# Eight apart instead of four apart: where the rows of an expert lie in its 64 partitions

## What was changed

`n` is a row's number within its expert, and the column of the constant is the partition, within the expert's 64, that the row gets. Before, rows 0 to 31 fill partitions 0 to 31 in steps of four (0, 4, ..., 28, 1, 5, ...) and rows 32 to 63 fill partitions 32 to 63 in the same way. After, rows go over all 64 partitions in steps of eight (0, 8, ..., 56, 1, 9, ...). Only the constant differs; the program is the same.

```diff
     n = np.arange(ROWS)
-    t[:, C_IOTA + 4 * (n % 8) + n // 8 % 4 + 32 * (n // 32)] = n
+    t[:, C_IOTA + 8 * (n % 8) + n // 8] = n
     return t
```

## The computation

```python
expert_id = g_idx * E_PER_GROUP + e_idx                 # two experts for each token
gates = jnp.sum(jax.nn.one_hot(expert_id, N_EXPERTS) * e_w[..., None], axis=1)
for e in range(N_EXPERTS):                              # 32 experts
    he = jax.nn.silu(xt @ w_gate[e]) * (xt @ w_up[e])   # 1024 -> 256
    out = out + gates[:, e:e + 1] * (he @ w_down[e])    # 256 -> 1024
```

## The kernel as it stood

| what | value |
|---|---|
| time, median of 3 runs | 668.96 us (668.07 to 669.53) |
| the profiled execution's own time | 670.55 us |
| its span | 668.6 us |
| its mean granted TensorE clock | 0.985 |
| PE busy | 589.4 us (88%) |
| DVE, ACT, POOL busy | 265.9, 152.9, 56.0 us |
| moved by DMA | 178.79 MB, 267 GB/s over the span |

### Its profile

One profiled execution on the slowest core, in us unless ns is written; L12 is line 12 of the kernel. 1 busy time (PEld: TensorE's weight loads), 2 busy tenths in 40 slices (PEclk: granted clock), 3 DMA queues, 4 the chain that ended last, 5 costly groups with the idle time before them and its releaser, 6 DMA issues.

```text
span 668.6 us, 9881 instructions
## 1 busy us (share of the span) xinstructions
PE 589.4 (88%) x3973; PEld 351.1 (53%) x3973; DVE 265.9 (40%) x494; ACT 152.9 (23%) x316; POOL 56.0 (8%) x79
## 2 busy tenths in 40 slices
PE   0899999999999999999999989989998997777874
PEld 0766565655855455554444676454554554444431
DVE  1513999999444324420533462110111100000156
ACT  3311000011234445532222441121111111110152
POOL 6000000100000000000000011111221121110001
PEclk9999999999799899999999999999999999999997
DMA  9999956000003974006412548999999999999788
GB/s 328 346 370 395 411 216 252 3 12 1 1 1 140 403 293 180 1 0 249 191 77 86 219 162 347 420 424 424 424 422 424 424 421 425 423 424 426 328 343 257
DMA packets 48648, 178.79 MB, mean 267 GB/s; under 512 B 5444, under 2 KB 11941, under 8 KB 36298
## 3 DMA queue, kind: packets, MB, share of 16 engines
q1 hardware_dynamic: 41296, 164.31, 61.3%
q0 software_dynamic: 6016, 12.10, 5.4%
q10 hardware_dynamic: 1274, 1.52, 0.6%
HBM read 163.31 MB, written 21.78 MB: 277 GB/s over the span
## 4 chain that ended last, share of the span: by engine, by line
PE 67%; DMA 17%; issue 4%; ACT 3%; PEld 3%; SPq 2%; DVE 2%; ACTq 1%; PEldq 0%; DVEq 0%; POOLq 0%
PE ps L1963 12%; PE ps L1576 12%; DMA arena<-in_w_down 11%; PE ps L1830 10%; PE ps L1979 7%; PE ps L1581 5%; PE ps L1577 3%; PE ps L1789 3%; PE ps L1822 3%; DMA arena<-in_w_ada 2%; PE ps L1594 2%; DMA x<-in_x_sample 2%; DMA arena<-y_d 2%; PE ps L1776 2%; PE ps L1793 2%
## 5 line engine op out<-in xcount | busy, mean ns | idle before, releaser
L1963 PE MATMUL ps<-arena 128*64 128x256 f32 x992 | 111.2, 380 | 12.1 <-DMA arena<-in_w_up 5.6
L1576 PE MATMUL ps<-arena 128*128 128x512 f32 x200 | 103.1, 597 | 0.8 <-issue 0.6
L1963 PEld LDWEIGHTS ps<-arena 128*64 128x64 f32 x992 | 72.9, 137 | 53.6 <-issue 14.4
L1190 DVE SCALAR_TENSOR_TENSOR arena<-arena 128x655 f32<-128x655 f32 x116 | 94.8, 897 | 0.4 <-issue 0.2
L1979 PE MATMUL ps<-arena 128*64 128x512 f32 x256 | 58.5, 598 | 16.1 <-ACT arena L1030 11.7
L1830 PE MATMUL ps<-arena 128*128 128x512 f32 x160 | 69.7, 594 | 1.9 <-DVE arena L1308 1.0
L1581 PE MATMUL ps<-cst,arena 128*128 128x128 f32 (+2 forms) x349 | 52.3, 299 | 20.0 <-DVE arena L1129 17.6
L1577 PEld LDWEIGHTS ps<-arena 128*128 128x128 f32 x200 | 38.0, 190 | 47.8 <-issue 47.8
L1581 PEld LDWEIGHTS ps<-cst,arena 128*128 128x128 f32 (+2 forms) x349 | 44.9, 181 | 30.3 <-issue 27.5
L1830 PEld LDWEIGHTS ps<-arena 128*128 128x128 f32 x160 | 30.0, 190 | 38.1 <-issue 37.0
L1495 DVE TENSOR_TENSOR arena<-arena,ps 128x256 f32<-128x256 f32 x16 | 6.7, 421 | 108.6 <-ACT arena L1059 108.6
(11 more groups left out here) (284 smaller groups left out, 598.2 us busy)
## 6 DMA issues: line engine op xcount, KB each, us to landing
arena<-in_w_up SPq DMA_DIRECT2D x15, 2048.0 KB, 30.1
arena<-in_w_down SPq DMA_DIRECT2D x15, 2048.0 KB, 26.6
arena<-in_w_gate SPq DMA_DIRECT2D x14, 2048.0 KB, 26.2
arena<-in_w_ada SPq DMA_DIRECT2D x12, 2048.0 KB, 14.0
y_d<-arena SPq DMA_DIRECT2D x1, 5120.0 KB, 29.3
arena<-y_d SPq DMA_DIRECT2D x10, 512.0 KB, 9.1
arena<-in_w_out SPq DMA_DIRECT2D x1, 4096.0 KB, 13.7
arena<-ada_d SPq DMA_DIRECT2D x8, 512.0 KB, 7.2
```

Of the source, the lines that this page charges most:

```text
L1190: ins = dve.scalar_tensor_tensor(dst, src, w, dst, ALU.mult, ALU.add)
L1576: mm(pp(name)[:, 0:TS], lhs(k), rhs_s(k), start=k == 0, stop=k == steps - 1)
L1963: last = mm(ps[a:a + ROWS, s, n * FE:(n + 1) * FE], src[:, k, a:a + ROWS], w[:, j, k * FE:(k + 1) * FE], start=k == 0, stop=k == KD - 1)
```

## On the chip

Change in run time: +1.5%.

The kernel after the change takes 678.67 us (median of 4 runs, 676.90 to 680.56) beside 669.25 us for the kernel before (median of 4 runs): a ratio of 1.0149, 95% interval 1.0118 to 1.0181. It is slower by 9.4 us, in the range and 1.2 us above the predicted 677.5 us. The profiled execution took 676.90 us, with a span of 674.9 us and a mean granted clock of 0.98.

A forecast was written before the change was run, and what follows sets the result against it. The prediction took the weight stream on the DMA engines to bound the expert stage: 70 extra rows on a heavy engine, 11 to 14 us, less 4 us, add 7 to 10 us. It forecast 677.5 us, range 670 to 684.

The forecast's parts named there:

- What bounds the stage: End of the expert stage: set by the weight stream, waiting 33.87 us for the last w_down, all 16 DMA engines nearly full.
- Which engine gets a row: Gathers and scatters: partition picks the engine, four neighbours plus four 32 further; 5 rows each before, 8 or 2 after.
- The rival that the prediction named: Gathers and scatters: rows dealt to engines without regard to partition, nothing moves, 669 us; chance of the same time 0.11.
- The sum: Expert stage: 70 rows x 0.15 to 0.20 us, 11 to 14 us, less 4 us, gives 7 to 10 us.
- The first term: Heavy engine in the expert stage: 70 rows x 0.15 to 0.20 us, 11 to 14 us beyond the mean engine.
- The lead taken off: End of the weight stream before the change: the mean engine is early by 4 us, subtracted from the loss.
- the price of a row: Gathers and scatters: a 4 KB row costs 0.15 us of an engine by bandwidth, 0.20 us by the software queue's share.
- the count: Heavy engine in the expert stage: 36 extra rows for the gathers and 34 for the scatters, 70 rows, an estimate.
- The first gather: First gather on the chain, 4.26 us before the change: grows by about 0.5 us.

## Afterwards

### Why the prediction came out, and which steps missed

**The main cause, shown:** the change moves no byte more, but it gives half of the DMA engines most of the gathered and scattered rows, and the weight stream, which sets the end of the expert stage, ends with the busiest engine. The stage grew from 239.5 to 250.0 us. For 8 us near its end only half of the engines' time was busy (a mean share of 0.50 to 0.53), and of the 16 steps in which the last piece of the weights reported its landing eight came by 622.1 us and eight only from 635.5 us on (before the change all 16 were spread from 624.6 to 636.0 us). A layout that is even over the engines, in other partitions than the old one, brought the stage back to 239.4 us. The changed layout rolled by four partitions in every second pair, which evens out only the sum, brought it back to 239.3 us.

- *What bounds the stage.* Said: the weight stream, with all engines full until shortly before its end. Right: both before and after, the stage ends when the last piece of the weights (w_down) has landed, and what follows stays at 32.5 us. The wait for that piece grew by only 0.8 us, to 34.70 us; the rest of the loss had built up before, as the piece was issued 9.6 us later after the first gather.
- *Which engine gets a row.* Said: four neighbouring partitions and the four that lie 32 further share an engine. This was inferred from the trace of before, whose tail of only 8 us excluded engines of eight neighbouring partitions. Right as far as the runs can tell: counted by these groups, the busiest engine has 176 rows with the rolled layout, 181 with the old one and with the even one in other partitions, 222 with the rows in plain order and 244 after the change, and the stage took 239.3, 239.5, 239.4, 243.8 and 250.0 us. The Trainium skill, "DMA: Bandwidth & Descriptors", section "The descriptor swizzle", describes these groups for a plain transfer to 128 partitions; the times here agree with it for gathers and scatters that leave partitions out. That a row is tied to an engine by number is read from times and shares, since no row of the trace names an engine; an SBUF port that goes with the engine could not be told apart from it. The rival that the prediction named, rows dealt without regard to the partition, would have left the time at 669 us and falls.
- *The sum.* Said: 70 rows beyond the mean on a heavy engine, 11 to 14 us, less the 4 us by which the mean engine was early, 7 to 10 us. The first term was sized too small: counted from the routing, the busiest engine has 244 - 154 = 90 rows beyond the mean after and 181 - 154 = 27 before. With 40 rows in every expert it would be 8 - 5 = 3 for each of 16 gathers and 15 scatters, 93; the uneven sizes of the experts take 3 rows off this, and not 23. The net of 63 rows at 0.15 to 0.20 us gives 9.5 to 12.6 us; the stage grew by 10.5 us and the median by 9.4 us. A 4 KB packet of the gathers and scatters took 0.16 us in the trace, which makes 63 rows 10 us. The lead taken off, 4 us, agrees with 27 rows at 0.15 us. So the mechanism held, and the price of a row too, but the count was low by 20, and the forecast lay 1.2 us below the measured median.
- *The first gather.* Said: 0.5 us longer. It missed: 4.26 us before and 4.28 us after, and the median gather landed 10.9 and 11.0 us after its issue. One gather's time does not follow its busiest engine's rows here; only the total counted.
- *What stays open.* The price of a row is not constant. With rows laid in plain order the busiest engine had 41 rows more than before, and the stage grew by 4.3 us, where 63 rows cost 10.5 us. There few engines are late, and after the change half of them are. Whether that is the reason, or engines differ in what else they carry, was not tried.

### What to carry to other kernels

In a DMA-bound stage, ask which engine moves which partition, not only how many bytes move: indirect DMAs that leave partitions out can load the engines unevenly, and the stream ends with the busiest. The tail of the DMA share gives the first sign: here a share that fell to one half and stayed there was half of the engines done, and 6.9 of the 10.5 us lost lay in the larger area above the tail. Evenness was needed in the sum over the stage and not in each DMA. The weights have ten places into which the light engines could run ahead here: with the changed layout half of the steps of a piece came some 15 to 20 us before the other half.

### What the runs showed of the hardware that was not expected

Engines at a full share moved less while the load was uneven: 401 GB/s at a share of 1.01 from 570 to 590 us after the change, where the kernel before moved 423 GB/s at 1.01 in the same stretch. So a full share is not a full rate, and about a third of the loss (3.6 of 10.5 us) lies ahead of the visible tail. The packets of the trace tell where it went. The usual 8 KB packet of the weights took 0.309 us in both kernels, but in that stretch 13 packets took 0.8 to 1.7 us after the change, and none over 0.53 us before. What all long packets there took beyond 0.309 us adds up to about 16 us of the 320 us that 16 engines have in 20 us, which is the 5% by which the rate fell. They start while SyncE is still issuing a piece (four of them at 578.1 to 578.4 us, while a piece was issued from 577.5 to 582.0 us). This fits light engines that had used up all that was queued and took the next piece as it came, in time that the share counts as busy; no run tried it.
